# First projection block of an encoder kernel: order of the splits, an engine for the state's low parts, and 16 products of a zero tile

### Which function is being tuned?

```python
def rms_norm(x, g):
    xf = x.astype(F32)
    y = xf * lax.rsqrt(jnp.mean(xf * xf, axis=-1, keepdims=True) + EPS)
    return (y * g.astype(F32)).astype(x.dtype)
...
h = rms_norm(x, g_mix[layer])
p = h @ w_in      # (256, 2048) @ (2048, 11296), float32
...
x = x + token_mixers(h, ...)       # gated DeltaNet and differential attention
x = x + hier_moe(rms_norm(x, g_ffn[layer]), ...)   # 32 experts
return rms_norm(x, g_final)
```

### What does the change do?

In the first block ScalarE copies two weight chunks ahead of the first part of the state and stays two further ahead than before. VectorE makes the low parts of two weight chunks ahead of the state's first low part, and of the state's eight low parts it keeps only that first one; the other seven go to GpSimd, with a semaphore of their own. TensorE gets ten products of a zero tile by itself before x arrives, and six more behind the two products with the tile of ones; they are written to a bank of PSUM that nothing reads before it is started anew.

```diff
@@ TensorE
+            def warm_up(n):
+                for _ in range(n):
+                    mm(bank(1)[:, 0:P], zeros, zeros, start=True, stop=True)
+
+            pe.wait_ge(zeros_in, 1)
+            warm_up(10)
             pe.wait_ge(table_in, 16)
             for t in range(TT):
                 pe.wait_ge(x_in[t], 16)
...
                 last = mm(bank(0)[:, t * P:(t + 1) * P], ones, row_diag[:, t, :], start=True, stop=True)
             last.then_inc(set_pe, 1)
+            warm_up(6)
...
                 if b == 0:
-                    pe.wait_ge(set_dve, HT_LOW[s])
+                    pe.wait_ge(set_dve, HT_MADE[s] + (s == 0))
+                    if s:
+                        pe.wait_ge(h_low, s)
@@ ScalarE
+            feed(2)
             for k in range(8):
                 act.wait_ge(set_dve, HT_MADE[k])
                 line(act_(h_part[0][:, 2 * k:2 * k + 2, :], hT[:, 2 * k:2 * k + 2, :], ACT.Copy))
-                feed(2 * k + 2)
+                feed(2 * k + 4)
@@ GpSimd
+            for k in range(1, 8):
+                pool.wait_ge(set_act, 5 + k)
+                j = slice(2 * k, 2 * k + 2)
+                tt_(h_part[1][:, j, :], hT[:, j, :], h_part[0][:, j, :].bitcast(F32), ALU.subtract).then_inc(h_low, 1)
@@ VectorE
+            V.memset(zeros, 0.0).then_inc(zeros_in, 1)
...
-            for k in range(9):
-                if k < 8:
-                    (two tiles of hT)
-                if k:
-                    (low part of the state's pair k - 1)
-                    feed(2 * k)
+            for k in range(8):
+                (two tiles of hT)
+                if k == 0:
+                    feed(2)
+                    dve.wait_ge(set_act, 5)
+                    line(tt_(h_part[1][:, 0:2, :], hT[:, 0:2, :], h_part[0][:, 0:2, :].bitcast(F32), ALU.subtract))
+                else:
+                    feed(2 * k + 2)
```

More of the change, by code:

```diff
@@ L85 @@
 DIAG = 7
-HT_MADE = [DIAG + 3] + [DIAG + 5 + 3 * k for k in range(7)]
-HT_LOW = [DIAG + 6 + 3 * k for k in range(7)] + [DIAG + 25]
+HT_MADE = [DIAG + 3] + [DIAG + 6 + 2 * k for k in range(7)]
+FIRST_LOW = DIAG + 4
 PARTS_ACT, SET_ACT = 12, 17
-AB_SUMS, AB_X, G_READY, GC_READY, COLS_READY = 38, 41, 43, 50, 51
+AB_SUMS, AB_X, G_READY, GC_READY, COLS_READY = 31, 34, 36, 43, 44
 SMALL_ALL = 16 * 10
@@ L370, in encoder @@
         set_junk = [at(SETUP + 2048 * (t + 1), D) for t in range(TT)]
-        w_ab = at(SETUP, KC, 32)
+        w_ab, zeros = at(SETUP, KC, 32), at(A_TMP + 1024, P)
         conv_rows, gffn_rows = at(SETUP + 512, P), at(SETUP + 640, P)
@@ L438, in encoder @@
         split_h, split_l = sem("split_h"), sem("split_l")
-        chunk_used = sem("chunk_used")
+        chunk_used, h_low, zeros_in = sem("chunk_used"), sem("h_low"), sem("zeros_in")
         y_split_h, y_split_l = sem("y_split_h"), sem("y_split_l")
@@ L1495, in feed @@
                     fed[0] += 1
-            for k in range(9):
-                if k < 8:
[L1500 to L1506, removed]
-                if k:
[L1508 to L1511, removed]
-                    feed(2 * k)
+            for k in range(8):
+                if k == 6:
+                    dve.wait_ge(set_pe, 3)
+                for c in (2 * k, 2 * k + 1):
+                    b = 2 + c // 2 if c < 12 else (c - 12) // 2 + 2
+                    line(stt_(hT[:, c, :], bank(b)[:, (c % 2) * T:(c % 2) * T + T], gmix_c[:, c:c + 1], rstd_row,
+                              ALU.mult, ALU.mult))
+                assert line.n == HT_MADE[k]
+                if k == 0:
+                    feed(2)
+                    dve.wait_ge(set_act, 5)
+                    line(tt_(h_part[1][:, 0:2, :], hT[:, 0:2, :], h_part[0][:, 0:2, :].bitcast(F32), ALU.subtract))
+                    assert line.n == FIRST_LOW
+                else:
+                    feed(2 * k + 2)
             dve.wait_ge(small_in, SMALL_ALL)
```

### What did one profiled run look like?

How to read it: one execution, slowest core, us unless ns; L and a number is a source line. 1 busy time by engine, 2 the same in 40 slices (tenths; PEclk the granted TensorE clock), 3 DMA queues, 4 the chain that set the end, 5 groups by cost and what they waited for, 6 DMA issues and landing times. The chain is left out here.

```text
span 1886.8 us, 28891 instructions
## 1 busy us (share of the span) xinstructions
PE 1807.2 (96%) x12231; PEld 1162.0 (62%) x12231; DVE 897.8 (48%) x1491; ACT 542.5 (29%) x894; POOL 82.2 (4%) x56
## 2 busy tenths in 40 slices
PE   7999999999999999999899999999999999999995
PEld 7978999987787778888743444433444434444342
DVE  6865557655646776675423333323323333333233
ACT  5643333443445666444410000001000100000003
POOL 0011020020200000110000000000000000000001
PEclk9999999999999999999999999999999999999998
DMA  6533423423333447757599999999999999999995
GB/s 239 182 132 113 135 91 128 142 93 133 113 113 124 144 156 251 289 201 264 204 382 421 421 421 421 421 421 421 421 421 420 421 421 421 421 421 421 422 420 238
DMA packets 127997, 539.80 MB, mean 286 GB/s; under 512 B 15601, under 2 KB 15867, under 8 KB 78075
## 3 DMA queue, kind: packets, MB, share of 16 engines
q1 hardware_dynamic: 127595, 537.92, 72.6%
q10 hardware_dynamic: 272, 0.01, 0.0%
HBM read 535.80 MB, written 2.10 MB: 285 GB/s over the span
## 5 line engine op out<-in xcount | busy, mean ns | idle before, releaser
L659 PE MATMUL banks<-rounded 128*128 128x256 f32 (+1 forms) x1280 | 448.0, 350 | 4.6 <-DVE rounded L1494 4.6
L1494 DVE TENSOR_TENSOR rounded<-arena,rounded 128x512 fp32r<-128x512 f32 x480 | 336.9, 725 | 205.2 <-ACT rounded L1177 202.4
L661 PE MATMUL banks<-rounded 128*128 128x256 f32 (+1 forms) x1280 | 434.2, 339 | 0.0
L660 PE MATMUL banks<-rounded 128*128 128x256 f32 (+1 forms) x1280 | 434.1, 339 | 0.0
L1177 ACT ACTIVATE rounded<-arena 128x512 fp32r<-128x512 f32 x480 | 295.4, 630 | 377.9 <-PE banks L661 374.9
L1026 PE MATMUL banks<-arena 128*64 128x512 f32 x1400 | 367.3, 597 | 4.1 <-DMA arena<-in_w_exp_up_dram 3.5
L1897 DVE SCALAR_TENSOR_TENSOR arena<-banks,arena 128x512 f32<-128x512 f32 x248 | 186.1, 750 | 220.0 <-PE banks L1067 206.7
L659 PEld LDWEIGHTS banks<-rounded 128*128 128x128 f32 x1280 | 246.0, 192 | 39.8 <-issue 6.6
L661 PEld LDWEIGHTS banks<-rounded 128*128 128x128 f32 x1280 | 245.7, 192 | 26.3
L660 PEld LDWEIGHTS banks<-rounded 128*128 128x128 f32 x1280 | 246.2, 192 | 22.9
L1026 PEld LDWEIGHTS banks<-arena 128*64 128x64 f32 x1400 | 108.5, 137 | 184.1 <-issue 182.5
(11 more groups left out here) (269 smaller groups left out, 1193.4 us busy)
## 6 DMA issues: line engine op xcount, KB each, us to landing
arena<-in_w_exp_down_dram SPq DMA_DIRECT2D x89, 1024.0 KB, 26.3
arena<-in_w_in_dram SPq DMA_DIRECT2D x88, 1024.0 KB, 4.9
arena<-in_w_exp_up_dram SPq DMA_DIRECT2D x88, 1024.0 KB, 24.5
arena<-in_w_exp_gate_dram SPq DMA_DIRECT2D x87, 1024.0 KB, 25.7
upper<-in_w_exp_gate_dram SPq DMA_DIRECT2D x41, 1024.0 KB, 26.0
upper<-in_w_exp_up_dram SPq DMA_DIRECT2D x40, 1024.0 KB, 25.7
upper<-in_w_exp_down_dram SPq DMA_DIRECT2D x39, 1024.0 KB, 26.3
arena<-in_w_out_dram SPq DMA_DIRECT2D x16, 1024.0 KB, 5.4
```

The source lines that it names most:

```text
L659: mm(out, lh, rh, start=first, stop=False, skip_group_check=True)
L660: mm(out, lh, rl, start=False, stop=False, skip_group_check=True)
L661: return mm(out, ll, rh, start=False, stop=final, skip_group_check=True)
L1494: tt_(low, unit(m // 4)[:, m % 4, :], high.bitcast(F32), ALU.subtract).then_inc(split_l, 1)
```

### What were the times without the change?

| what | value |
| --- | --- |
| median of three runs | 1889.42 us |
| the profiled execution: its time, its span | 1888.64 us, 1886.8 us |
| mean granted TensorE clock of the span | 0.988 |
| busy share of TensorE, VectorE, ScalarE, GpSimd | 96%, 48%, 29%, 4% |
| first work of TensorE (turning x) | at 6.28 us |
| the two products with the tile of ones (L645) | at 11.57 us, four instructions, 0.71 us |
| DMA in the expert stage, 1000 to 1400 us | share 1.01, 421 GB/s |
| TensorE's wait for VectorE ahead of the first product of parts (L659) | 4.2 us |

### Did it help?

About level: a run takes 0.18% less time than it did.

The changed kernel took 1883.55 us (median of 20 runs, 1880.35 to 1887.97) against 1888.01 us for the kernel before (median of 20 runs, 1884.29 to 1890.21). The ratio is 0.9982, with a 95% interval of 0.9975 to 0.9990: some 3.4 us faster, clear of noise, and about twice the 1.6 us of the forecast. The ratio is not that of the two medians, which lie 4.5 us apart; the means lie 3.0 us apart.

What follows compares the result with a forecast made beforehand. TensorE was taken to set the pace in the first 40 of 1887 us; 0.6 us from the start and 1 us from the clock make 1.6 us earlier, for 1887.2 us, range 1882.5 to 1890.5.

Steps and rivals of the forecast that it cites:

- The start: First block: with fewer splits ahead of it, TensorE's first product of parts comes about 0.6 us earlier than 16.49 us.
- The clock in the first block: Zero products shorten TensorE's half-clock stretch: about 1.7 us back if the clock stays up, nearly none if not; 1 us taken.
- the sum was taken to pass through unchanged: Behind the first block: the 1.6 us reaches the end, blocks there being bound by TensorE and expert loads following its slots.
- GpSimd "stays off the path": First block: GpSimd's low part takes about 1.15 us, VectorE 2.3 us per pair of chunks, TensorE at full clock 2.85.
- VectorE's relief "buys nothing": First block: taking low parts off VectorE gains no time, since TensorE was already the slower one.
- The rival, 6 us slower: First block: zero products or GpSimd's low parts hold TensorE up, for 1895 us; chance 0.04 for slower by over 0.3%.
- The ten early products: Ahead of x: some 20 instructions of 0.2 us on TensorE, over near 5 us, ahead of 6.28.

Runs made afterwards that it cites:

- the order alone: The changed kernel without all 16 zero products, keeping the new order of splits and GpSimd's low parts: 1886.97 us, 0.9996 of the kernel before.
- the wait at the start filled to its end: The changed kernel with 14 zero products in place of 6 behind the products with the tile of ones: 1884.45 us, 0.9983 of the kernel before.

### Why was the prediction right in its range and short in its sum?

**The main cause.** The zero products, through TensorE's clock. With them alone the kernel before went from 1888.76 to 1884.28 us (ratio 0.9981, 0.9971 to 0.9991); with all the rest of the change but without them it took 1886.97 us (0.9996, 0.9987 to 1.0005); the full change gave 0.9982. Set beside each other, the fastest of the eleven runs without the zero products took 1885.55 us, and six of the eleven with them alone took 1884.28 us or less. Of the sixteen, the six behind the products with the tile of ones are enough: with the whole change but the ten ahead of x the ratio was 0.9979 (0.9970 to 0.9988). As to the clock, in three of the four profiles with zero products and the new order it stayed at 1.00 from 16 to 21 us, and in the fourth it was 0.66; in the four others it was 0.50 to 0.66. The one profile of the kernel before with the zero products alone is among these four and shows no gain, so where that kernel wins its time is not shown.

**The start, 0.6 us: right.** The forecast had the first product of parts start at 15.9 us; it started at 15.87 us, against 16.49 us. By itself the order did not move the time beyond noise.

**The clock in the first block, taken as 1 us: it lies between the two values that were then seen.** In the first profile of the changed kernel the clock fell as the first parts came and the block, counted from the products with ones, was 0.95 us shorter than before; in the second it stayed at 1.00 and the block was 1.80 us shorter. With the 0.6 us of the start taken off, that is 0.3 and 1.2 us, where the forecast had nearly none if the clock fell and 1.7 us if it stayed. Two of its readings were off. The six zero products filled 1.5 us and left 2.2 us of wait, not roughly 2 and then 1 to 2. And the pace is not 7 and 9.5 instructions per us: such counts take in instructions that reach over the edges of a stretch. In the profile before, products of parts start every 0.21 us at half clock and every 0.12 us at full, 4.7 and 8.3 per us, so the 4.1 us at half clock cost 1.8 us. The Trainium skill, in "TensorE: Matmul & The Clock Gate", in the part on the clock gate, has it that "the default state is throttled, and activity releases the throttle", and that one kernel shows another number of slow products from run to run; these two profiles agree with the latter: from 16 to 21 us the granted clock was 0.66 in one and 1.00 in the other.

That stretch in the first of the two:

```profile
16.00:21.00 5.00, 5.00 (x30) 5.00 (x31) 4.82 (x10) 3.57 (x6) 2.88 (x2) 0.66 0.66 238
```

**The step that failed: the sum was taken to pass through unchanged, "since the blocks behind are bound by TensorE".** That missed a second place, in code that the change doesn't touch. Near 112 us TensorE waits 1.76 us for ScalarE and then runs sixteen products of one column. In the profile before the clock fell there to 0.50 for 6.8 us, and it took 8.66 us between two marks for which the changed kernel, at 1.00, took 5.45 us. This 3.2 us is more than all that was won in the first block (0.9 us by 41 us in the same pair of profiles). That the place can carry such a sum was shown apart from the change: the kernel before with seven zero products in that wait alone took 1884.04 us, a ratio of 0.9983 (0.9974 to 0.9992), as much as the change itself.

Nor does the forecast say from what time it took the 1.6 us: 1887.2 us lies between 1887.0 (from the profiled 1888.64) and 1887.8 (from the median of three, 1889.42).

**Why so much of it came with this change is not shown.** The eight profiles of this study have 8.6 us at that place in three (the kernel before, the order alone, the zero products alone), 7.0 in one (the wait at the start filled to its end) and 5.4 to 5.5 in four. The program there is the same in all but the one with its wait filled. From the end of the first block to this place every profile without that fill takes 69.3 us at a clock of 1.00, so what the start wins arrives here whole, and the seven sort by the time of arrival: 8.6 us where the products behind the wait start at 111.58 to 111.66 us, 5.4 to 5.5 where they start at 110.28 to 110.69, and 7.0 at 110.03. A start that is 0.9 us or more ahead may thus have moved the place out of the fall. That is a rival to chance, and seven profiles can't tell the two apart. Chance has a part, for the times of one program fall into groups too: the 35 runs of the kernel before leave a gap of 2 us, with 13 between 1883.55 and 1886.41 us (mean granted clock 0.989 to 0.991) and 22 between 1888.39 and 1890.62 (0.987 or 0.988). No profile of an execution from the lower group was taken. In the 20 runs of the changed kernel the time follows the mean granted clock, from 0.993 at 1880.35 us to 0.988 at 1887.97 us. Further on the same is seen: from 360 to 380 us the clock is 0.91 in four profiles, among them both kernels' first ones, 0.83 in two and 1.00 in the two that were furthest ahead at the routing's root. What decides between holding and falling stays open; no run here separates it.

**GpSimd "stays off the path": wrong, for a small amount.** The forecast priced a low part at 1.15 us, and it took 1.71 us on average. The 1.15 us were right for GpSimd's own work; the overlap with VectorE was not. In the five profiles with GpSimd's low parts each of the 35 ends 1.14 to 1.18 us behind the end of the weight parts that VectorE was making when it began. Their lengths run from 1.29 to 1.82 us, so it is the end that is fixed: GpSimd stood until VectorE's subtractions, which read two tiles from SBUF, were through, and then took its 1.15 us; with the pair at 17.32 to 18.61 us it began at 18.03 and ended at 19.76. The Trainium skill, in "GPSIMD Engine Reference", section "Key points", has GpSimd share its SBUF interfaces with VectorE and contend with VectorE instructions that read two inputs from SBUF. The traces agree, with 0.6 us of standing in most of the low parts. While the clock was at half, TensorE was too slow to notice; with the clock at 1.00 it idled 0.42 us until GpSimd's first low part was done.

**VectorE's relief "buys nothing": right.** Behind 21 us TensorE was busy without a break in the first block in every profile, with the low parts on VectorE or on GpSimd.

**The rival, 6 us slower, didn't come.** The ten early products took 4.64 us, more than the 4 us of twenty instructions at 0.2 us, and were over at 5.7 us and not near 5, still ahead of x at 6.2 us.

### What carries over to other kernels?

Ahead of a change to the start of a kernel that TensorE bounds, list every stretch in which the granted clock is below 1.00, not only the one that the change aims at: here one in untouched code was worth as much as the whole change, and seven zero products in a wait of 1.76 us won as much by themselves. No run had both, so whether the two gains add is not known. Of the zero products laid into waits, those between the last real work and the next earned the gain here, and those into the wait for a load could be left out. A low part moved to GpSimd is no free overlap where VectorE reads two tiles from SBUF beside it. And compare one profile with one profile only down to what the clock did in each; a difference of 0.2% needs the medians of many executions.

### What did the hardware show that was not expected?

- The same program kept full clock through its first block in one execution and fell in another, at the very start of the first real products (0.97 in 15 to 16 us, then 0.50), with a wait of 2.2 us ahead of them in both.
- Behind a wait of 1.76 us and sixteen products of one column (3.18 us at falling clock, 1.84 us at full) there were 6.8 us at half clock in three of the seven profiles that have this wait, 3.4 us in one and none in three.
- GpSimd took 1.71 us for a subtraction of 128x512 elements that VectorE did in 0.69 us; 1.15 us of it came behind the end of VectorE's own subtractions, each time.
